# A two-layer hybrid decoder trunk on eight cores: C times h held in SBUF, a later group norm step, more weight buffers for the second FFN, and norm weights folded into w_out_ssd

**Trace summary.** The page is one execution under the profiler, slowest core; times in us unless marked ns, Lnnn a source line. Parts: engine busy times, 40 slices in busy tenths (PEclk is TensorE's granted clock), DMA queues, the critical chain, the costliest instruction groups (busy, mean ns, idle before and its releaser), DMA issues.

```text
span 3717.1 us, 59776 instructions; the slowest of 8 cores (3699.2 to 3717.1 us)
## 1 busy us (share of the span) xinstructions
PE 3510.1 (94%) x22207; PEld 1763.8 (47%) x22207; DVE 1723.1 (46%) x3530; ACT 1497.6 (40%) x2638; POOL 815.3 (22%) x996
## 2 busy tenths in 40 slices
PE   4999999889999998999999999999999999899998
PEld 2554445544444444554445544455444444455443
DVE  3332227657575843323223222376666676432333
ACT  4221216646565653313213112266565656331232
POOL 1110102424334340101101101024252535100000
PEclk9999999999999999999999999999999999999999
DMA  8899876596866545787846768444858554455363
GB/s 154 148 140 155 128 121 173 156 255 193 221 199 190 159 120 120 131 125 125 130 86 121 124 129 138 94 140 133 266 170 246 173 184 140 119 90 91 48 131 84
DMA packets 139493, 543.83 MB, mean 146 GB/s; under 512 B 17712, under 2 KB 19408, under 8 KB 137168
## 3 DMA queue, kind: packets, MB, share of 16 engines
q0 software_dynamic: 54560, 230.81, 38.6%
q1 hardware_dynamic: 84656, 309.20, 25.5%
HBM read 717.43 MB, written 91.05 MB: 218 GB/s over the span
## 4 chain that ended last, share of the span: by engine, by line
PE 75%; DVE 8%; ACT 6%; DMA 6%; issue 4%; POOL 1%; DVEq 0%; SPq 0%; POOLq 0%; ACTq 0%
PE psum L506 75%; DMA ws<-ffn_w_gu 3%; DVE n_tmp L494 1%; ACT L503 1%; DMA ws<-wscr 1%; ACT E L503 1%; ACT n_tmp L503 1%; ACT Rb L503 1%; DVE E L494 1%; ACT psum L503 1%; DVE xdt L485 1%; DVE vT L485 1%; DVE x L494 0%; DVE psum L485 0%; DVE sT L485 0%
## 5 line engine op out<-in xcount | busy, mean ns | idle before, releaser
L506 PE MATMUL psum<-P,ws 128*128 128x512 bf16 x5120 | 1160.8, 383 | 55.8 <-DMA ws<-ffn_w_gu 17.0
L506 PE MATMUL psum<-Q,ws 128*128 128x512 bf16 x5120 | 1146.6, 381 | 33.4 <-DVE vT L485 11.2
L506 PEld LDWEIGHTS psum<-P,ws 128*128 128x128 bf16 x5120 | 494.6, 99 | 640.6 <-issue 97.9
L506 PEld LDWEIGHTS psum<-Q,ws 128*128 128x128 bf16 x5120 | 493.3, 98 | 608.1 <-issue 53.7
L485 DVE TENSOR_TENSOR hid<-f_sg,psum 128x512 bf16<-128x512 f32 (+1 forms) x440 | 267.4, 608 | 910.7 <-PE psum L506 865.9
L506 PE MATMUL psum<-hid,wdq 128*128 128x512 bf16 (+1 forms) x3520 | 650.4, 347 | 0.5 <-DMA wdq<-ffn_w_down 0.5
L503 ACT ACTIVATE f_sg<-psum 128x512 f32<-128x512 f32 (+1 forms) x440 | 233.4, 531 | 820.3 <-PE psum L506 819.9
L506 PEld LDWEIGHTS psum<-hid,wdq 128*128 128x128 bf16 x3520 | 314.2, 98 | 331.4 <-issue 1.2
L494 DVE SCALAR_TENSOR_TENSOR x<-psum,modT,x 128x512 f32<-128x512 f32 x192 | 144.0, 750 | 487.9 <-PE psum L506 487.8
L518 POOL DMA_DIRECT2D ws<-ffn_w_gu x176 | 93.9, 538 | 613.4 <-PE psum L506 608.1
L503 ACT ACT_TABLE_LOAD x130 | 166.8, 1283 | 135.9 <-DVE xS L485 75.4
(11 more groups left out here) (211 smaller groups left out, 3482.4 us busy)
## 6 DMA issues: line engine op xcount, KB each, us to landing
ws<-wscr SPq DMA_DIRECT2D x336, 512.0 KB, 4.6
ws<-ffn_w_gu POOLq DMA_DIRECT2D x176, 512.0 KB, 9.2
wdq<-ffn_w_down POOLq DMA_DIRECT2D x64, 704.0 KB, 8.2
ws<-w_ada POOLq DMA_DIRECT2D x72, 512.0 KB, 7.7
Rb<-ascr SPq DMA_DIRECT2D x64, 512.0 KB, 5.2
wscr<-w_in POOLq DMA_DIRECT2D x50, 512.0 KB, 13.1
xscr<-x SPq DMA_DIRECT2D x32, 512.0 KB, 8.6
x<-xscr SPq DMA_DIRECT2D x32, 512.0 KB, 10.3
```

What stands on the lines that cost most here:

```text
L506: self.put(self.e.matmul(out, lhsT=lhsT, rhs=rhs, start=start, stop=stop), name, key)
```

**Starting point.**

- time, median of 3: 3715.05 us (3715.0 to 3721.23)
- the profiled execution's own time: 3718.67 us
- its span, slowest core (7): 3717.1 us
- spans of the eight cores: 3699.2 to 3717.1 us
- PE (TensorE) busy: 3510.1 us, 94%
- DVE (VectorE) busy: 1723.1 us, 46%
- ACT (ScalarE) busy: 1497.6 us, 40%
- POOL (GpSimd) busy: 815.3 us, 22%
- granted TensorE clock, core 7: 0.988

**Computes.**

```python
def trunk_layer(x, c, s_ssm, buf_xbc, buf_sc, ...):
    mod = silu(c) @ w_ada + b_ada                       # 9 shifts, scales and gates
    h = modulate(rmsnorm(x, norm_ffn1), sh1, sc1)
    x = x + 0.5 * g1 * swiglu(h, ffn1_w_gu, ffn1_w_down)          # FFN 1, D_FF = 2816

    h = modulate(rmsnorm(x, norm_mix), sh2, sc2)
    z, xbc, dt_raw, sc_b, sc_c, sc_h, gate_ssd, gate_sc = split(h @ w_in)
    xbc_c = silu(causal_dwconv4(xbc) + ssd_conv_b)
    y, s_new = ssd_scan(xs, softplus(dt_raw + bias), a, bs, cs, s_ssm)
    y = (y + xh * ssd_d) * silu(z)
    y = group_rmsnorm(y, ssd_norm, 4)                   # ssd_norm: 1024 weights
    y_ssd = y @ w_out_ssd
    u = causal_dwconv3(sc_c * sc_h)                     # C times h, three taps
    y_sc = (sc_b * u) @ w_out_sc
    merged = sigmoid(gate_ssd) * y_ssd + sigmoid(gate_sc) * y_sc
    x = x + g2 * (merged @ w_o)

    h = modulate(rmsnorm(x, norm_ffn2), sh3, sc3)
    x = x + 0.5 * g3 * swiglu(h, ffn2_w_gu, ffn2_w_down)          # FFN 2
    return x, s_new, new_buf_xbc, new_buf_sc
# two layers, D_MODEL = 1024, 16 heads of 64, state 128, chunk 128; then a last rmsnorm
```

**Patch.** The product of C and h goes into the SBUF tile that held C, and the taps, the first product and the history read it there; the copy of C two groups on waits for the taps. The multiplication by ssd_norm leaves the group norm: it is applied once per layer to the four blocks of w_out_ssd ("fold", in the first FFN), which are then stored to wscr in place of being cast. The group norm step comes one slot later. Buffers 9 to 12 lie over the region of tile 2's finished mixer input and are open at the start of the second FFN with four of the others' kind, with `lead` 3 in place of 2. Sums of squares for the next norm start later and closer together, those of tile 3 for the second FFN go from VectorE to GpSimd, and the merge of pieces 6 and 7 goes from GpSimd to VectorE.

```diff
-HELD_US = dict(sc=1.0, sh=3.5, sb=1.5, gs=1.0, os=1.5, gd=1.0, od=1.5, wo=1.5)
+HELD_US = dict(sc=1.0, sh=1.5, sb=1.5, gs=1.0, os=1.5, gd=1.0, od=1.5, wo=1.5)
...
+    def more(self, l, i):
+        lo = NSLOT + (0 if l else NMORE)
+        for buf in reversed(range(lo, lo + NMORE)):
+            self.ring.insert(0, buf)
+            self.left[buf] = 1
+            self.last.pop(buf, None)
+            self.opened[buf] = ("pod", i, i)
...
+    def fold(self, i, l, b):
+        n = self.block("fold", l, B_OSSD + b)
+        self.use(n, i, "wst%d" % self.W[n]["buf"], n)
+        self.put(i, "fold", l, n)
...
-        late = GROUP_US[512] * 2 if kind == "sh" and cc == 0 and q != SMP else 0.0
-        self.held[b] = self.clock + late + (1.5 if q == SMP else HELD_US[kind])
+        self.held[b] = self.clock + (1.5 if q == SMP else HELD_US[kind])
...
-                self.put(min(c0 + (base + o) * u, d0 + 1), step, c)
+                late = 1 if step in ("g", "n") and ci != 3 else 0
+                self.put(min(c0 + (base + o + late) * u, d0 + 1), step, c)
...
         for j, it in enumerate(self.sums(l, *nid, "pool")):
-            self.put(c0 + (25 + 2 * j) * u, *it)
-        self.put(d0 + 2 * v, "st", (l,) + nid, 5)
-        self.put(d0 + 3 * v, "rs", (l,) + nid, 5)
+            self.put(c0 + (34 + j) * u, *it)
+        self.put(d0 + 5, "st", (l,) + nid, 5)
+        self.put(d0 + 6, "rs", (l,) + nid, 5)
...
-                    self.put(s["i"], "sq", (l, 2, s["k"]), s["m"], "dve")
+                    self.put(s["i"], "sq", (l, 2, s["k"]), s["m"], "pool" if s["k"] == 3 else "dve")
...
-            f, mid, d, e = self.ffn(l, 1, SA, 2, False, ...)
-            for i, k in ((f, 3), (f + 1, SMP)):
+            self.more(l, max(s["i"] for s in self.S if s["kind"] == "od"))
+            f, mid, d, e = self.ffn(l, 1, SA, 3, False, ...)
+            for i, k in ((f + 1, 3), (f + 3, SMP)):
...
-            self.spread(self.applies(l, 2, 3), f, f + 3)
-            self.spread(self.applies(l, 2, SMP), f + 2, f + 8)
+            self.spread(self.applies(l, 2, 3), f + 1, f + 5)
+            self.spread(self.applies(l, 2, SMP), f + 4, f + 10)
...
+    def merged(m):
+        return "mmv" if m >= 6 else "mm"
...
                 if m >= 2:
-                    ac.wait_ge("shm", AT["sh", l, k, m - 2])
+                    ac.wait_ge("shu", AT["sh", l, k, m - 2])
...
-            ac.act(p_u[m % 2][:], pb(s["bank"]), AF.Identity, scale=w(2))
-            ac.acopy(hist_s[:, m, :], pb(s["bank"], 2, 510), "shh", i)
+            ac.act(p_u[m % 2][:], p_c[m % 2][:], AF.Identity, scale=w(2))
+            ac.acopy(hist_s[:, m, :], p_c[m % 2][:, 510:512], "shh", i)
...
-            ve.tt(ps, p_c[m % 2][:], ps, ALU.mult, "shm", i)
+            ve.tt(p_c[m % 2][:], p_c[m % 2][:], ps, ALU.mult, "shm", i)
...
-            ve.stt(ub[:, d:512], pb(S[i]["bank"], 512 - d), w, ub[:, d:512], ...)
+            ve.stt(ub[:, d:512], p_c[m % 2][:, 0:512 - d], w, ub[:, d:512], ...)
...
-        def normed(src, dst, l, name, key):
-            for m in range(8):
-                ve.stt(dst(m), src[:, m, :], vecsT[:, m, V_SSDN(l):V_SSDN(l) + 1], pb(4, 128, 128 * (m // 2)), ALU.mult, ALU.mult, ...)
+        def normed(src, dst, name, key):
+            two = lambda a: a.rearrange("p (g q) f -> p g q f", q=2)
+            r = pb(4).rearrange("p (g f) -> p g f", g=4).unsqueeze(2).to_broadcast([128, 4, 2, 128])
+            ve.tt(two(dst), two(src), r, ALU.mult, name, key)
...
+                elif step == "fold":
+                    l, n = it[1:]
+                    w = ws[W[n]["buf"]]
+                    v = V_SSDN(l)
+                    ve.wait_ge(ws_name(n), n)
+                    ve.tt(w[:], w[:], vecsT[:, :, v:v + 1].to_broadcast([128, 8, WB]), ALU.mult, "fold", n)
```

More of the change, by code:

```diff
@@ L23 @@
 NSLOT = 5
-NEARLY = 9
+NMORE = 4
 C_Z, C_XBC, C_SCB, C_SCC, C_SCH, C_GSSD, C_GSC = 0, 1024, 3072, 4096, 5120, 6144, 7168
@@ L71, in cast_list @@
     out += [B_OSC + b for b in range(4)]
-    out += [C_GSSD // WB + b for b in range(4)] + [B_OSSD + b for b in range(4)] + [B_WO + b for b in range(4)]
+    out += [C_GSSD // WB + b for b in range(4)] + [B_WO + b for b in range(4)]
     return out
[L76 to L83, removed]
 def flies(l, k, c, b):
@@ L100, in __init__ @@
         self.chunks = []
+        self.ring = list(range(NSLOT + NMORE))
+        self.left = {NSLOT + i: 2 for i in range(NMORE)}
+        self.last, self.opened = {}, {}
         self.build()
@@ L108, in block @@
     def block(self, src, l, b):
-        self.W.append(dict(n=len(self.W), src=src, l=l, b=b, free=None, at=0))
-        return len(self.W) - 1
+        n, buf = len(self.W), self.ring.pop(0)
+        self.W.append(dict(n=n, src=src, l=l, b=b, free=None, at=0, buf=buf, prev=self.last.get(buf), opened=self.opened.pop(buf, None)))
+        self.last[buf] = n
+        if buf >= NSLOT:
+            self.left[buf] -= 1
+        if buf < NSLOT or self.left[buf]:
+            self.ring.append(buf)
+        return n
+    def more(self, l, i):
[5 more added lines that the diff above has]
+            self.opened[buf] = ("pod", i, i)
     def mix(self, l, k, c, b):
@@ L146, in finals, with ffn @@
         return self.sums(2, 0, k) + [("st", (2, 0, k), bank), ("rs", (2, 0, k), bank)] + [("fa", k, kc) for kc in range(8)] + [("out", k)]
-    def ffn(self, l, which, tiles, lead, split, ada, casts):
+    def ffn(self, l, which, tiles, lead, split, ada, casts, folds=()):
         first = len(self.S)
         blocks = {}
-        ada, casts = list(ada), list(casts)
+        ada, casts, folds = list(ada), list(casts), list(folds)
         ticks = [0, len(casts), 11 - lead + 8]
@@ L197, in ffn @@
                 tick()
+                if folds:
+                    self.fold(s["i"], *folds.pop(0))
         while casts:
             self.put(len(self.S) - 1, "cast", *casts.pop(0))
-        assert not ada
+        assert not ada and not folds
         return first, mid, down, len(self.S)
@@ L323, in tile @@
                     self.put(d0 + 1, "lda", l, b)
-                o = d0 + 2 + 22 * j // n
+                o = d0 + 2 + 20 * j // n
                 if j == 2 and n > 5:
@@ L373, in build @@
             self.spread(self.norm(l, 0, 0, 6) + self.norm(l, 0, 1, 6), mid + (34 if l == 0 else 6), e - 4)
-            f, mid, d, e = self.ffn(l, 0, SB, 0, True, A(0, 5, 6) if l == 0 else A(1, 6, 8), C0[12:] if l == 0 else C1[34:44])
+            f, mid, d, e = self.ffn(l, 0, SB, 0, True, A(0, 5, 6) if l == 0 else A(1, 6, 8), C0[12:] if l == 0 else C1[34:40], [(l, b) for b in range(4)])
             self.spread(self.norm(l, 1, SMP, 6), f + 8, d - 2)
@@ L387, in build @@
             self.mixer(l)
-            f, mid, d, e = self.ffn(l, 1, SA, 2, False, (A(0, 8, 9) + A(1, 0, 2)) if l == 0 else A(1, 8, 9), C1[:12] if l == 0 else [])
-            for i, k in ((f, 3), (f + 1, SMP)):
+            self.more(l, max(s["i"] for s in self.S if s["kind"] == "od"))
+            f, mid, d, e = self.ffn(l, 1, SA, 3, False, (A(0, 8, 9) + A(1, 0, 2)) if l == 0 else A(1, 8, 9), C1[:12] if l == 0 else [])
+            for i, k in ((f + 1, 3), (f + 3, SMP)):
                 self.put(i, "st", (l, 2, k), 5 if k == 3 else 7)
                 self.put(i, "rs", (l, 2, k), 5 if k == 3 else 7)
-            self.spread(self.applies(l, 2, 3), f, f + 3)
-            self.spread(self.applies(l, 2, SMP), f + 2, f + 8)
+            self.spread(self.applies(l, 2, 3), f + 1, f + 5)
+            self.spread(self.applies(l, 2, SMP), f + 4, f + 10)
             for p in range(4):
@@ L396, in build @@
                 self.put(f + 1, "xl2", l, 1, p)
-            self.spread(self.norm(l, 2, 0, 6) + self.norm(l, 2, 1, 6), mid + 6, e - 4)
+            self.spread(self.norm(l, 2, 0, 6) + self.norm(l, 2, 1, 6), mid + 12, e - 4)
             f, mid, d, e = self.ffn(l, 1, SB, 0, l == 1, A(1, 2, 4) if l == 0 else [], C1[12:24] if l == 0 else [])
@@ L418, in build @@
         for n, b in enumerate(self.W):
-            b["at"] = self.W[earlier(n)]["till"] if n >= NEARLY else 0
+            b["at"] = self.W[b["prev"]]["till"] if b["prev"] is not None else (b["opened"][2] if b["opened"] else 0)
 SHARED = {}
@@ L629, in build_program @@
                     alloc(f"{r}S", [128, 8, 128], BF16, at=b0 + 16384)])
-    ws += [alloc(f"ws{NSLOT + i}", [128, 8, WB], BF16, at=PQ + 18432 + 4096 * i) for i in range(NEARLY - NSLOT)]
+    ws += [alloc(f"ws{NSLOT + i}", [128, 8, WB], BF16, at=PQ + (18432 if i < NMORE else 0) + 4096 * (i % NMORE)) for i in range(2 * NMORE)]
     f_sq = alloc("f_sq", [128, 512], BF16, at=PQ)
@@ L812, in build_program @@
     MERGE = {s["i"]: n % 2 for n, s in enumerate(t for t in S if t["kind"] == "od")}
+    MORE_LAST = {}
+    for b in W:
+        if b["buf"] >= NSLOT:
+            MORE_LAST[(0, 0, 0) if b["l"] == 0 and b["src"] in ("ada", "gu0") else (b["l"], 2, 0)] = b["n"]
     def ws_name(n):
```

(89 more changed lines are left out.)

**Forecast.** TensorE, busy 94% of the span, was taken as the bound, with only about 207 us idle to win. The second FFN's 12, the mixer's 12 and the merges' 2 summed to 26 us, taking 3715 to 3689 us, range 3668 to 3711.

**After the run.** New time over old: 1.0108, so slower.

The kernel became slower: 3761.24 us against 3718.14 us for the kernel before on the same chip, a ratio of 1.0108 with a 95% interval of 1.009 to 1.0127. The forecast was 3689 us.

The account below looks back on a forecast made before the run.

Parts of the forecast that it names:

- C times h in SBUF frees a bank earlier and shortens VectorE's queue: Mixer: a PSUM bank comes free some 3 us earlier; with VectorE's shorter queue, vT and xd waits fall by 12 us.
- The merges of pieces 6 and 7 on VectorE: Merges m>=6, added on VectorE itself, shave 2 of the 4.7 us that TensorE waited for GpSimd's m.
- The single multiplication in the group norm: Mixer: eight steps, 2.7 us a chunk, become one of about 1.4 us, relieving VectorE of about 43 us over 32 chunks.
- The second FFN: Its start: four more buffers and three leading pairs on tile 2 fill TensorE's idle time, 6 us per layer, 12 us.
- The weights multiplied into w_out_ssd: First FFN: eight added multiplications of a weight block, 2048 elements each, with VectorE about a third busy, counted as nothing.
- The way in which it could end slower: Short-convolution groups and tile norms: new waits, about 1 us at each of 32 groups over the gain, for 3725 us.

**Why the prediction was wrong.**

The main cause of the slowdown is that VectorE was given instructions whose two inputs both lie in SBUF, in the mixer, where GpSimd is busy beside it for 38% of the time (322 of 854 us in layer 0, some 290 of them sums and products of SBUF tensors). C times h kept in SBUF, made alone in the kernel before, took it from 3720.2 to 3770.14 us (ratio 1.0136). With C times h back in PSUM and the last quarter of the merges back on GpSimd, everything else of the change kept, the ratio fell from 1.0108 to 0.998.

The profile shows the two engines holding each other up. The two taps that VectorE computes on C times h went from 743 and 745 to 964 and 923 ns. These are averages: taps with no GpSimd arithmetic beside them took 749 ns in the median and those with it 1408, while taps that read PSUM took 743 either way. The merges with none beside them took 691 to 693 ns, the others 1254 to 7094; the longest stood beside eight norm products that GpSimd ran one after another. The Trainium skill has this in "SBUF — State Buffer", section "Who interferes with whom": a VectorE instruction with two SBUF inputs contends with a GpSimd instruction that reads SBUF, and one with at most one SBUF input, outside the two-port modes, doesn't. The trace agrees on both sides: the taps on xBC, which still read PSUM, stayed at 735 to 744 ns. The section calls this contention an exclusive lock. That fits, but of the six merges that met several of GpSimd's instructions in a row only one got in after the first; the other five waited for the last.

Point by point:

- *C times h in SBUF frees a bank earlier and shortens VectorE's queue: 12 us.* This step failed. It priced the taps at what they cost with PSUM as input. They cost 25.5 us more over the kernel, in front of the product that TensorE waits for. With both edits put back the ratio is 0.998, with the merge alone put back 1.0067: in this kernel C times h in SBUF costs 0.0087 of 3718 us, some 32 us. With the merges on GpSimd and the taps in SBUF, the old plan of the banks made the kernel slower still (1.01), so the loss isn't in the plan. VectorE's idle time for ScalarE's copy of C, which now waits for the taps, grew from 15.0 to 18.1 us only; neither that wait nor the new order of VectorE's steps was tried by itself.
- *The merges of pieces 6 and 7 on VectorE: 2 us.* This step failed too. Instead of 4.7 us for GpSimd's m TensorE waited 16.0 us for VectorE's; putting them back gave 3742.06 us where the change had 3761.24.
- *The lower clock.* The sum had no term for it. Of the 41.6 us that the span grew, 21.9 are the same matmuls at a lower granted clock. Behind the wait for the longest merge, 4.1 us of idle TensorE are followed by 6.6 us at a granted clock of 0.52.
- *The single multiplication in the group norm: 1.4 us in place of 2.7 us a chunk, 43 us off VectorE.* The duration was nearly right (1.22 us), the total was too large: the eight short instructions overlapped, and their group was busy 68.8 us, so 29.8 us were saved. The step from there to a third to a half of TensorE's waits for VectorE's vT and xd (29.4 us) had no row behind it, and it failed too. With the two harmful edits put back the wait for xd is gone, but that for vT is 33.4 us, so the two together grew, and the mixers take 1641 us against 1640.7 before. In that kernel TensorE also waits 9.4 us for a load of the samples' SSD state, which was 0.2 us before; it comes with another part of the change, and no run isolates which. What the single multiplication is worth by itself stays open.
- *The second FFN: 12 us.* Right in kind, and too small. The stages that hold the second FFNs were 6.1 and 9.4 us shorter after the change, and 11.0 and 10.4 us with the two edits put back. Near the starts TensorE's waits of 4.1 and 4.3 us for ScalarE's f_sg fell to 0.5 us each, and those of 3.6 and 2.1 us for ffn_w_gu went. No run took the buffers and the third pair apart from the rest.
- *The weights multiplied into w_out_ssd: nothing.* On VectorE they cost 18.2 us, and TensorE has no wait that they end. But the first FFN of layer 0 ended 9.9 us later. The trace shows GpSimd's queue standing 17.3 us for the store of such a block to land before it could load the next block into that buffer; behind it stood the load of wdq, the down-projection weight, for which TensorE then waited 7.3 us. The wait for wdq is 8.8 to 11.9 us on the slowest core of every profiled kernel that has this part and 0.5 us in the kernel before; no run isolates it.
- *The way in which it could end slower.* It named the longer hold of C times h and the squares moved onto GpSimd, with about 1 us of new waits at each of 32 groups, and gave 3725 us; from the forecast of 3689 us that makes 3721. Slower had a chance of 0.05. It found the right edit and the wrong mechanism: the time went into longer instructions.

The rival explanation, that the group norm step in its later slot holds up VectorE's queue, falls as the cause of the loss. With the step in its earlier slot and all else of the change kept, the ratio was 1.0122. With the step left late and the two harmful edits put back it was 0.998, though VectorE still stood 61.0 us for ScalarE at the step.

**What to carry to other kernels.**

Before an operand is moved from PSUM to SBUF to free a bank, count the SBUF inputs of the VectorE instructions that read it, and look at what GpSimd does in that stretch: here a second SBUF input cost more than the bank was worth. A small step given to an engine "because it is faster" has to be priced beside its neighbours. Look also at what a load is queued behind: here one stood behind a 17.3 us wait for a store, and TensorE then waited 7.3 us for it. When TensorE sets the time, price the matmuls at a lower clock behind a wait as well: behind the wait of 4.1 us here they cost about 3 us, and over the span they were half of the loss.

**What the runs showed that was not expected.**

- VectorE can wait through a whole run of GpSimd instructions: the merge that started 3.4 us into eight of them took 7.09 us and ended 0.55 us after the last. One merge got in after the first instead; it took 1.38 us, and the GpSimd product that followed 1.71 where 1.28 is usual. In the mean GpSimd pays less: its product of two SBUF tensors into E went from 1058 to 1116 ns.
- Sums of the sample tile's norm (128x128, two SBUF inputs) went from 287 to 562 ns on average in every kernel with tile 3's sums on GpSimd, and stayed at 287 in the kernel before with only C times h moved. Seven of them in each layer take 1248 to 1261 ns; they run on VectorE beside those sums, and the rest take 284 as before.
- The same edit costs different amounts in different company: C times h in SBUF cost 50 us alone (3720.2 to 3770.14), but about 32 us inside the change. Why they cost less there wasn't tried by itself; VectorE has 29.8 us less of the norm to do there.
